# A fifth place for expert weights, straight expert code, and tap rows in a home of their own

## The edit

Five places hold expert weights instead of four: the new one lies wholly in `proj_raw`. To make room there, the normed rows have two buffers instead of one for each tile and are stored by ScalarE's queue, tile by tile; gathered rows, turned rows, hidden rows and results move to other addresses. The down weights of experts 3 and 4 are loaded into the upper parts of the two slots that hold the output matrix, ahead of the first expert's weights. The expert loops are written out on all engines. The tap rows have a home in `qkv_raw`; they are loaded with the next layer's gain behind the last expert weight, and TensorE turns them behind the fourth tile's rows. All three first projection weights of the next layer are loaded during the last experts. At the start of the program the rows arrive tile by tile, the identity matrix behind the first tile, and the other constants behind the first projection weight.

```diff
+PLACES = 5
...
-        hst = [qkv_raw[:, D * (3 + i):D * (3 + i) + D] for i in range(2)]
+        hst = [qkv_raw[:, 2560 + D * i:2560 + D * i + D] for i in range(2)]
+        state_rows = qkv_raw[0:28, 4608:4608 + CCH]
...
-        state_rows = proj_raw[0:28, 0:CCH]
...
-        h2 = cut(NT * D).rearrange("p (t d) -> p t d", t=NT)
-        rows_in = [proj_raw[0:CAP, D * i:D * i + D] for i in range(3)]
...
+        h2 = [cut(D) for _ in range(2)]
+        rows_in = [proj_raw[0:CAP, 0:D], proj_raw[0:CAP, D:2 * D], proj_raw[CAP:128, 0:D]]
+        ident_in = [ident[0:CAP, 0:CAP], ident[0:CAP, 0:CAP], ident[CAP:128, CAP:128]]
...
-        HOME = (2, 0, 1, 2, 0, 1, 0, 1, 3, 2, 0, 1, 2, 3, 0, 1)
+        HOME = (0, 1, 2, 0, 1, 2, 0, 1, 3, 2, 0, 1, 2, 3, 0, 1)
...
+        SLOT_OF = {0: 2, 3: 0, 4: 1}
+
         def up_home(e):
...
+            if e % PLACES == 1:
+                return work[:, 0:4096]
+            if e % PLACES == 2:
+                return proj_raw[:, 2048:6144]
+            slot = SLOT_OF[e % PLACES]
+            return ring[:, slot * SLOT:slot * SLOT + 4096]
...
-            sp.dma_start(x[:, 0:NP, :], ins["x_prompt"].rearrange("b (t p) d -> p (b t) d", p=128)).then_inc(x_loaded, 16)
-            sp.dma_start(x[0:NS, NP, :], ins["x_sample"].rearrange("b s d -> (b s) d")).then_inc(x_loaded, 16)
-            sp.dma_start(consts[:, :], c_dram).then_inc(consts_loaded, 16)
-
+            for t in range(NP):
+                sp.dma_start(x[:, t, :], ins["x_prompt"].rearrange("b (t p) d -> t p (b d)", p=128)[t]).then_inc(x_loaded[t], 16)
+                if t == 0:
+                    sp.dma_start(consts[:, 0:128], c_dram[:, 0:128]).then_inc(ident_loaded, 16)
+            sp.dma_start(x[0:NS, NP, :], ins["x_sample"].rearrange("b s d -> (b s) d")).then_inc(x_loaded[NP], 16)
...
             conv_loads(0)
-            for n in range(3):
+            stream(0, 0)
+            sp.dma_start(consts[:, 128:NCONST], c_dram[:, 128:NCONST]).then_inc(consts_loaded, 16)
+            for n in range(1, 3):
                 stream(0, n)
...
+                down_load(3)
+                down_load(4)
+                sp.wait_ge(*used_up(12))
+                up_load(0)
+                down_load(0)
+                sp.wait_ge(s.mix_ready, 1)
+                up_load(1)
+                sp.wait_ge(s.act_filled, A_AT[("mixT", NT - 1, 1)] + 1)
+                sp.wait_ge(pool_stored, (L + 1) * (16 * STORES))
+                down_load(1)
+                up_load(2)
+                down_load(2)
+                sp.wait_ge(*used_up(14))
+                up_load(3)
+                sp.wait_ge(*used_up(15))
+                up_load(4)
+                for e in range(PLACES, NE + 1):
+                    if e < NE:
+                        sp.wait_ge(s.vec_filled, V0 + 2 * (e - PLACES) + 2)
+                        up_load(e)
+                    if e > PLACES:
+                        sp.wait_ge(s.act_filled, A0 + 2 * (e - 1 - PLACES) + 2)
+                        down_load(e - 1)
                 if L + 1 < DEPTH:
                     gain_load(L + 1)
-                    for n, e in ((0, NE - 4), (1, NE - 2)):
+                    conv_loads(L + 1)
+                    for n, e in ((0, NE - 4), (1, NE - 3), (2, NE - 2)):
                         sp.wait_ge(s.act_filled, A0 + 2 * e + 2)
                         stream(L + 1, n)
...
-                if L + 1 < DEPTH:
-                    stream(L + 1, 2)
-                    sp.wait_ge(got_used, L * NT + 1)
-                    conv_loads(L + 1)
...
+                    act.wait_ge(s.rows_ready, NT + i + 1)
+                    for k in range(2):
+                        at = NTOK * k + 128 * t
+                        act.dma_start(h_rows[at:at + r, :], h2[i % 2][0:r, :]).then_inc(h2_stored[i % 2], 16)
...
-            pe.wait_ge(consts_loaded, 16)
+            pe.wait_ge(ident_loaded, 16)
             for L in range(DEPTH):
...
-                pe.wait_ge(taps_loaded, L * 32 + 32)
-                bank, done = job(("tapsT",))
-                for c in range(NCT):
-                    mm = tr(bank[:, 28 * c:28 * c + 28], state_rows[:, 128 * c:128 * c + 128])
-                mm.then_inc(done, 1)
-
                 for t in range(NT):
...
+                    if t == NT - 2:
+                        pe.wait_ge(taps_loaded, L * 32 + 32)
+                        bank, done = job(("tapsT",))
+                        for c in range(NCT):
+                            mm = tr(bank[:, 28 * c:28 * c + 28], state_rows[:, 128 * c:128 * c + 128])
+                        mm.then_inc(done, 1)
                 after(("norm1", NT - 1, 1))
+                if L == 0:
+                    pe.wait_ge(consts_loaded, 16)
...
-                with pe.Fori(0, ELOOP // EUN) as rnd:
-                    for k in range(EUN):
-                        up(k + 1, rnd)
-                        rows_across(k + 2, rnd)
-                        down(k, rnd)
-                        hidden_across(k + 1, rnd)
...
+                for e in range(NE):
+                    if e + 1 < NE:
+                        up(e + 1)
+                    if e + 2 < NE:
+                        rows_across(e + 2)
+                    down(e)
+                    if e + 1 < NE:
+                        hidden_across(e + 1)
```

More of the change, by code:

```diff
@@ L328, in build @@
         tail_rows = proj_raw[0:27, NP * PW + BK:NP * PW + BK + CCH]
-        state_rows = proj_raw[0:28, 0:CCH]
         zeros = proj_raw[:, 5 * D:6 * D]
         conv_rows = proj_raw[0:NS, CCH:2 * CCH]
-        g_final = hst[0]
+        g_final = qkv_raw[:, 4608:4608 + D]
         cut = Cut(work)
@@ L380, in build @@
         cut = Cut(proj_raw)
-        h2 = cut(NT * D).rearrange("p (t d) -> p t d", t=NT)
-        rows_in = [proj_raw[0:CAP, D * i:D * i + D] for i in range(3)]
-        rows_out = [cut(D // 2) for _ in range(3)]
-        hidT = [cut(128) for _ in range(2)]
-        rowsT = [cut(KT * CAP) for _ in range(2)]
+        h2 = [cut(D) for _ in range(2)]
+        rows_in = [proj_raw[0:CAP, 0:D], proj_raw[0:CAP, D:2 * D], proj_raw[CAP:128, 0:D]]
+        ident_in = [ident[0:CAP, 0:CAP], ident[0:CAP, 0:CAP], ident[CAP:128, CAP:128]]
+        rows_out = [qkv_raw[:, 2 * D + D // 2 * i:2 * D + D // 2 * (i + 1)] for i in range(3)]
+        hidT = [qkv_raw[:, 3584 + 128 * i:3584 + 128 * (i + 1)] for i in range(2)]
+        rowsT = [work[:, 4096:4096 + KT * CAP], qkv_raw[:, 4096:4096 + KT * CAP]]
         got = [proj_raw[:, D * i:D * i + D] for i in range(2 * NT)]
         w_route = qkv_raw[:, 3840:3840 + KT * 36].rearrange("p (k n) -> p k n", k=KT)
-        junk1, junk2 = qkv_raw[:, 2 * D:3 * D], qkv_raw[:, 2 * D:3 * D]
+        junk1, junk2 = work[:, 0:D], qkv_raw[:, 2 * D:3 * D]
         cut = Cut(qkv_raw)
@@ L427, in build @@
         consts_loaded = lasting("consts_loaded")
-        x_loaded = lasting("x_loaded")
+        ident_loaded = lasting("ident_loaded")
+        x_loaded = [lasting(f"x_loaded{t}") for t in range(NT)]
         zeros_ready = lasting("zeros_ready")
@@ L439, in build @@
         tail_stored = lasting("tail_stored")
-        h2_stored = lasting("h2_stored")
+        h2_stored = [lasting(f"h2_stored{i}") for i in range(2)]
+        h2_per_buffer = [len(range(i, NT, 2)) for i in range(2)]
+        up_full = [lasting(f"up_full{i}") for i in range(PLACES)]
+        down_full = [lasting(f"down_full{i}") for i in range(PLACES)]
+        per_place = [len(range(i, NE, PLACES)) for i in range(PLACES)]
         route_loaded = lasting("route_loaded")
@@ L505, in __init__ @@
                 self.fb_added = signal("fb_added")
-                self.up_full = [signal(f"up_full{i}") for i in range(4)]
-                self.down_full = [signal(f"down_full{i}") for i in range(4)]
         of_layer = [Signals(L) for L in range(DEPTH)]
@@ L606, in expert_src @@
             return w1, w3, w2
+        SLOT_OF = {0: 2, 3: 0, 4: 1}
         def up_home(e):
-            slot = (2, None, 0, 1)[e % 4]
-            return work[:, 0:4096] if slot is None else ring[:, slot * SLOT:slot * SLOT + 4096]
-        def down_home(e):
-            slot = (2, None, 0, 1)[e % 4]
-            return proj_raw[:, 8192:10240] if slot is None else ring[:, slot * SLOT + 4096:slot * SLOT + 6144]
+            if e % PLACES == 1:
[4 more added lines that the diff above has]
+            return ring[:, slot * SLOT:slot * SLOT + 4096]
+        def down_home(e):
+            if e % PLACES == 1:
+                return proj_raw[:, 8192:10240]
+            if e % PLACES == 2:
+                return proj_raw[:, 6144:8192]
+            slot = SLOT_OF[e % PLACES]
+            return ring[:, slot * SLOT + 4096:slot * SLOT + 6144]
         def state_tile(g):
@@ L720, in _, with up_load @@
                     stream(L, n)
-                def up_load(e, k):
+                def up_load(e):
                     for i, src in enumerate(expert_src(L, e)[0:2]):
[L724 to L762, removed]
```

(128 more changed lines are left out.)

3 lines of the change are left out of this document (removed).

## The computation

```python
def decoder_layer(x, ...):
    h = rmsnorm(x, norm1_g)
    au, av, bq, bk, bv, cq, ck, cv, cz, cb, ca = split_cols(h @ w_in)
    ...
    qkv, conv_state = short_conv(jnp.concatenate([cq, ck, cv], axis=-1), conv_buf, c_conv_w)
    ...
    x = x + jnp.concatenate([out_a, out_b, out_c], axis=-1) @ w_out
    x = x + hier_moe(rmsnorm(x, norm2_g), w_group, w_router, w1, w3, w2)

def expert_mix(t, gates, w1, w3, w2):
    hid = jax.nn.silu(jnp.einsum('nd,edf->nef', t, w1)) * jnp.einsum('nd,edf->nef', t, w3)
    return jnp.einsum('nef,efd->nd', hid * gates[..., None], w2)
```

## Baseline

| what | value |
|---|---|
| median of 3 runs | 1,839.42 us (1,837.28 to 1,840.15) |
| the profiled execution | 1,845.39 us, span 1,843.6 us |
| TensorE busy, weight loads | 1,547.8 us (84%), 1,016.9 us |
| VectorE, ScalarE, GpSimd busy | 621.2, 382.5, 148.1 us |
| granted TensorE clock, mean | 0.896 |
| moved by DMA | 337.22 MB, mean 183 GB/s |
| expert weights into the ring | 144 loads of 1,024 KB, median 23.2 us to landing |
| expert weights into the work buffer / into `proj_raw` | 32 / 16 loads of 1,024 KB, median 21.4 / 29.4 us |
| instruction queues | 97 packets, 1.59 MB; 30 packets, 0.25 MB |

### Its profile

How to read it: one execution, slowest core, us unless ns; L and a number is a source line. 1 busy time by engine, 2 the same in 40 slices (tenths; PEclk the granted TensorE clock), 3 DMA queues, 4 the chain that set the end, 5 groups by cost and what they waited for, 6 DMA issues and landing times. The chain is left out here.

```text
span 1843.6 us, 31250 instructions
## 1 busy us (share of the span) xinstructions
PE 1547.8 (84%) x12952; PEld 1016.9 (55%) x12952; DVE 621.2 (34%) x1609; ACT 382.5 (21%) x947; POOL 148.1 (8%) x185
## 2 busy tenths in 40 slices
PE   5999978888879799888479999788889797987782
PEld 3466666777545454544244756667765455554451
DVE  2442235674422311111234422366653133111114
ACT  3212132231521111111222120323305111111112
POOL 0000000000000122222100000000000001222210
PEclk9999988896889799999879998789959897999996
DMA  7140120002691599999711401200027835999994
GB/s 289 48 148 2 61 98 2 2 2 81 201 353 66 189 385 392 398 399 398 284 30 47 149 17 45 97 2 2 2 80 241 314 122 211 388 393 395 399 396 189
DMA packets 107115, 337.22 MB, mean 183 GB/s; under 512 B 33660, under 2 KB 57468, under 8 KB 82284
## 3 DMA queue, kind: packets, MB, share of 16 engines
q1 hardware_dynamic: 87708, 305.80, 44.2%
q0 software_dynamic: 12464, 25.92, 4.0%
q10 hardware_dynamic: 6816, 3.67, 0.7%
HBM read 313.25 MB, written 37.80 MB: 190 GB/s over the span
## 5 line engine op out<-in xcount | busy, mean ns | idle before, releaser
L1656 PE MATMUL bank<-ring,proj_raw 128*64 128x256 f32 x1536 | 200.8, 416 | 46.9 <-DMA ring<-in_w 45.1
L1400 PE MATMUL bank<-ring,hT_raw 128*128 128x384 f32 (+2 forms) x768 | 228.0, 460 | 0.0
L1400 PEld LDWEIGHTS bank<-ring,hT_raw 128*128 128x128 f32 x768 | 148.4, 194 | 77.3 <-issue 3.3
L1656 PEld LDWEIGHTS bank<-ring,proj_raw 128*64 128x64 f32 x1536 | 126.9, 144 | 106.1 <-issue 57.6
L2314 DVE TENSOR_TENSOR qkv_raw<-qkv_raw,bank 128x128 f32<-128x128 f32 x64 | 18.4, 287 | 432.5 <-ACT qkv_raw L1070 432.5
L1337 PE MATMUL bank<-hT_raw,ring 128*128 128x512 f32 x288 | 128.9, 601 | 0.0
L1561 PE MATMUL bank<-ring,hT_raw 128*128 128x512 f32 x256 | 113.6, 597 | 0.0
L825 POOL DMA_INDIRECT proj_raw<-h_rows,idx x64 | 61.1, 955 | 647.7 <-DVE idx L1963 378.5
L1116 PE MATMUL bank<-work 64*64 64x64 f32 (+1 forms) x1608 | 66.6, 241 | 37.6 <-DVE work L1813 26.2
L1676 PE MATMUL bank<-ring,proj_raw 128*64 128x512 f32 x384 | 92.9, 604 | 1.3 <-issue 1.3
L1337 PEld LDWEIGHTS bank<-hT_raw,ring 128*128 128x128 f32 x288 | 54.0, 193 | 62.3 <-issue 61.5
(11 more groups left out here) (322 smaller groups left out, 2145.3 us busy)
## 6 DMA issues: line engine op xcount, KB each, us to landing
ring<-in_w SPq DMA_DIRECT2D x144, 1024.0 KB, 23.2
work<-in_w SPq DMA_DIRECT2D x32, 1024.0 KB, 21.4
proj_raw<-in_w SPq DMA_DIRECT2D x16, 1024.0 KB, 29.4
ring<-in_w_in SPq DMA_DIRECT2D x10, 1536.0 KB, 16.9
ring<-in_cache_win_k SPq DMA_DIRECT2D x12, 768.0 KB, 5.5
ring<-in_cache_win_v SPq DMA_DIRECT2D x12, 768.0 KB, 6.5
ring<-in_w_out SPq DMA_DIRECT2D x4, 2048.0 KB, 16.4
proj_raw<-y_rows SPq DMA_DIRECT2D x16, 512.0 KB, 7.2
```

Source lines behind the costliest of these rows:

```text
L1400: mm = pe.matmul(bank[0:ROWS[t], 0:w.shape[2]], hT[:, k, 128 * t:128 * t + ROWS[t]], w[:, k, :], start=k == 0, stop=k == KT - 1)
L1656: mm = pe.matmul(bank[CAP * j:CAP * j + CAP, 0:256].rearrange("p (w f) -> p w f", w=2), rowsT[k % 2][:, CAP * c:CAP * c + CAP], w13[:, :, ...
```

## Forecast, written ahead of the run

It took three stretches to matter, each with another bound, the expert stage being bound by transfers. The terms 2 x 7.9 + 9 + 6 summed to 31 us, so 1,808 us, range 1,797 to 1,821.

## On the chip

Run time went down by 1.1%.

The changed kernel took 1,817.82 us as the median of four runs (1,815.76 to 1,820.91), the kernel before 1,839.05 us (1,837.28 to 1,840.15, four runs). The ratio is 0.9887 with a 95% interval of 0.9869 to 0.9905, so the change is worth 21 us (17.5 to 24.1). The profiled execution of the changed kernel took 1,819.11 us, with a span of 1,817.1 us, 26.5 us shorter than the profiled one of before.

A forecast was written before the change was run, and what follows sets the result against it.

The forecast's parts named there:

- The expert stage: Expert stage, bound by transfers: a fifth place lets 3.15 MB arrive in the quiet stretch, saving 7.9 us for each layer.
- The turn between the layers: Between the layers: tap rows loaded early and turned later, third projection weight loaded before the turn; 9 us saved.
- The start: Program start: norm runs tile by tile under the loads; large constants hold first projection to about 21 or 22; 6 us.
- The way to a slower end: Expert stage: fetching unrolled code waits 23.2 us once in each layer, costing 46 us, giving about 1,855 us; slower 0.04.
- The end behind the last expert: After the last expert, at the kernel's end: claimed to be untouched by the change.

## Looking back

### Why the prediction was right in kind and too large in size

The main cause of the measured 21 us is the fifth place for expert weights, and of that place the bytes that arrive early, not its depth. With that place taken out of the changed kernel, the ratio to the kernel before rose from 0.9887 to 0.9969, which is 15 of the 21 us, and both expert stages went back from 251 to 258 us. With all five places kept, but the three weights of one expert issued only after the first up product, 12 us were lost and the stages took 258 and 259 us again. Writing the expert loops out in the kernel before, and nothing else, changed nothing (1.0007).

- **The expert stage: right in mechanism, a little too large.** The step was that one more expert's 3.15 MB land in the quiet stretch beside the output projection, at 399 GB/s worth 7.9 us in each layer. The stage's weight loads did fall from 84 to 81, and its bytes by 2.97 MB. The stages became 5.9 and 7.0 us shorter, 12.9 us in place of 15.8. At the measured mean of 387 GB/s, 2.97 MB are 7.7 us. Counted from the end of the first up product to the end of the last product, layer 0 carried 98.2 MB before and 96.3 MB after (382 and 383 GB/s), only 1.9 MB less. The likely reason is that the next layer's second projection weight is now issued 10.0 us ahead of the last product, where it was 2.8 us, so that part of it falls into the stage. Layer 1, with no layer behind it, carried 96.9 and 93.8 MB, 3.1 MB less, at 376 and 374 GB/s; the lower rate takes back about 1 us.
- **The turn between the layers: the wait was rightly read, one half of the term had the wrong sign.** The step was 8 us for tap rows loaded early and turned late, and 1 us more for the third projection weight loaded ahead of the turn. From the first join (of expert results with the rows) to TensorE's first product 8.6 us were saved (17.75 to 9.20 us). But the third weight is in flight while the last results are scattered and read back, and the join starts 1.8 us later (10.39 to 12.15 us after the last product). With only that weight put back behind the reads, it started 10.2 us after the last product and the turn took 35.4 us in place of 37.4. The turn's gain is 7.0 us where 9 were counted; with the third weight put back it was 8.9 us.
- **The start: the wrong wait was named.** The step was that the large constants, behind the first weight, would hold the projection to 21 or 22 us, a gain of 6. The first projection started at 23.32, a gain of 4.2 us (21.5 to 23.4 in all five kernels with the new start). What ends last ahead of it is the norm's chain, which hangs on the landing of the second tile: ScalarE squares the second tile before it takes the first tile's root. TensorE's first product came 3.99 us behind that second square (8.84 to 12.83), and with the fifth place taken out, where that square began at 7.00, again 3.98 us behind it (10.98). From there the norm's chain takes 10.5 us in each. The constants had landed by 22.38 us, so they came close: with the constants landing when they did, an earlier second tile would have gained 0.9 us at most.
- **The way to a slower end did not happen.** The step was that fetches of the longer code would wait behind saturated transfers. The instruction queue grew from 97 packets and 1.59 MB to 106 and 1.74 MB; with the loops alone written out, at the same 106 packets, the ratio was 1.0007.

The three measured terms make 12.9 + 7.0 + 4.2 = 24.1 us, against 31 in the prediction and 17.5 to 24.1 in the measured interval. The rest of the 26.5 us between the two profiled executions is mostly spread between traces: the first up product of each layer took 6.4 and 6.3 us in the trace before and 5.2 and 5.4 us after, and with only the loops written out 5.4 and 6.6 us. The end behind the last expert, which was counted as untouched, took 31.8 us before and 29.8 after (30.7 with only the loops written out, 29.8 to 30.2 in the five traces with the new start); part of that may be the change's. The mixers, whose instructions are as before, vary more than this: their stage took 599.7 to 608.4 us in the seven traces, without order between the kernels, and was 1.8 us longer after than before in the sum of both layers. The totals do not confirm start and turn as closely as the traces show them: with the fifth place taken out, the two were 12.2 us shorter than before in the trace, but the total was only 0.31% (0.09 to 0.54%), 6 us (2 to 10), below that of the kernel before. Single runs of the kernel before spread over 1,834.8 to 1,850.6 us, so a term of 2 us is seen in a stage of a trace and not in the total.

### What to carry to other kernels

When a stage is bound by transfers and an earlier stretch leaves the DMA idle, count for a further buffer the bytes that it lets in during the idle stretch, divided by the saturated rate, once for each time the stage runs. Here that count was 7.9 us and the stages gave 5.9 and 7.0; the same buffer without the early bytes gave nothing. Before a load is moved early into a gap, ask what else must pass through the same DMA engines in that gap: a load that nobody waits for can delay a short transfer on which the next stage hangs. Where work is let in tile by tile, look at which tile's arrival the engine's program order waits for; it may be the second.

### What the runs showed of the hardware that was not expected

The issue of a weight load on SyncE is not a fixed cost. In the timeline of SyncE's queue in the kernel after (start us, us), two loads took 0.80 us to issue early in the stage and 7.07 us later on:

```profile
683.06 0.80 SPq L742 DMA_DIRECT2D proj_raw<-in_w  x2
685.95 0.33 SPq L745 DMA_DIRECT2D proj_raw<-in_w  x1
...
710.76 7.07 SPq L742 DMA_DIRECT2D work<-in_w  x2
717.87 2.79 SPq L745 DMA_DIRECT2D ring<-in_w  x1
```

Six earlier weight loads of 1,024 KB had not landed at 683.06, and ten at 710.76. Over the whole trace a load issued with at most eight such loads in flight took 0.33 to 0.43 us to issue (medians by their number, loads other than expert weights not counted); with nine it took 2.25 us, with ten 2.58, and 8.7 us at most. SyncE has nothing else to do there. Where an engine that computes issues loads, that time would be its own; no run here tried it.

The same stage of mixers, with the same instructions, took 599.7 to 608.4 us, a spread of 1.4%. TensorE's granted clock goes with it: it was 0.90 in the shortest and 0.88 in the two longest, and TensorE was busy 524.9 us in the shortest and 535.8 us in the longest, while VectorE's busy time was 256.3 and 256.2 us. What the clock followed was not looked for.
